# Encoder layer on eight cores: the V tiles of branch B are loaded from ScalarE's queue

### Which function is being tuned?

```python
def dilated_attention(q, k, v, slopes):   # branch B, groups (window, dilation) = (128,1), (512,4), (2048,16)
    for gi, (window, dil) in enumerate(B_GROUPS):
        def gather(t):                    # every dil-th position forms one subsequence
            ...
        o, lse = banded_attention(gather(q)[:, :, :, None], gather(k), gather(v),
                                  slopes[gi][:, None], window // (2 * dil), dil)
        ...
    weights = jax.nn.softmax(jnp.stack(lses), axis=0)
    return jnp.einsum('gnsh,gnshd->nshd', weights, jnp.stack(outs))

def encoder_layer(x, mem, ...):
    h = rms_norm(x, g_mix)
    proj = h @ w_in                       # q, k, v of branches A and B, q of M, gate logits
    ...
    gates = jax.nn.sigmoid(gate_logits.reshape(n, s, N_BRANCH, D_MODEL) + b_gate)
    x = x + jnp.sum(gates * y_br, axis=2) @ w_out
    h2 = rms_norm(x, g_mlp)
    return x + jnp.square(jax.nn.relu(h2 @ w_up)) @ w_down
```

### What was edited?

The function that loads one V tile keeps its waits and its DMAs, but is called by the program of ScalarE at the same item of the plan, where the program of the sync engine called it before. Two helpers move with it.

```diff
+        def v_load(eng, q, ti):
+            kind, g, r, p0, S2 = tiles[ti]
+            i2, d = ti % RV, B_DIL[g]
+            q.wait_ge(s_pv, n_a if ti < RV else tile_final[ti - RV] + 1)
+            if kind == "R":
+                ring_landed(q, s_vst, NTT)
+                for kc in range(2):
+                    src = VB[2, 2048 * kc:2048 * (kc + 1), :].rearrange("(a rr) c -> a rr c", rr=16)[:, r:r + 2, :]
+                    eng.dma_start(out=vsl[i2][:, 2 * kc:2 * kc + 2, :], in_=src).then_inc(s_bv[i2], 16)
+                return
...
+            ring_landed(q, s_vst, NTT * (3 - g))
+            eng.dma_start(out=vsl[i2][:, c_lo:c_hi, :], in_=rows(k0, k1).rearrange("(kc a) c -> a kc c", a=128)
+                         ).then_inc(s_bv[i2], 16)
+            for k0, k1, a0, kc in vparts:
+                eng.dma_start(out=vsl[i2][a0:a0 + 64, kc, :], in_=rows(k0, k1)).then_inc(s_bv[i2], 16)
...
@@ scalar_program
+                elif kind == "vload":
+                    v_load(act, q, key[0])
...
@@ sync_program
-            def v_load(ti):
...
-                elif kind == "vload":
-                    v_load(key[0])
```

More of the change, by code:

```diff
@@ L838, in build_program, with strided, key_span @@
         gate_no = {fills[n]: k for k, n in enumerate(gates)}
+        def strided(rows, lo, hi, d, r):
+            return rows[lo * d + r:(hi - 1) * d + r + 1:d, :]
+        def key_span(ti):
+            kind, g, r, p0, S2 = tiles[ti]
+            return p0 - 64, p0 + 320, NT // B_DIL[g]
+        def v_load(eng, q, ti):
+            kind, g, r, p0, S2 = tiles[ti]
+            i2, d = ti % RV, B_DIL[g]
[6 more added lines that the diff above has]
+                return
+            k_lo, k_hi, Ls = key_span(ti)
+            vparts = []
+            if k_lo < 0:
+                vparts += [(0, 64, 0, 0), (0, 64, 64, 0)]
+            if k_hi > Ls:
+                vparts += [(Ls - 64, Ls, 0, 2), (Ls - 64, Ls, 64, 2)]
+            rows = lambda k0, k1: VB[g, k0 * d + r:(k1 - 1) * d + r + 1:d, :]
+            c_lo, c_hi = (1 if k_lo < 0 else 0), (2 if k_hi > Ls else 3)
+            k0, k1 = k_lo + 128 * c_lo, k_lo + 128 * c_hi
+            ring_landed(q, s_vst, NTT * (3 - g))
[3 more added lines that the diff above has]
+                eng.dma_start(out=vsl[i2][a0:a0 + 64, kc, :], in_=rows(k0, k1)).then_inc(s_bv[i2], 16)
         def tensor_program():
@@ L1586, in qa_load @@
                 sp.dma_start(out=qta[i][:], in_=QA[qt * QTA:(qt + 1) * QTA, :], transpose=True).then_inc(s_qa[i], 16)
[L1588 to L1593, removed]
             def kq_load(ti):
```

### What did one profiled run look like?

One profiled execution on the slowest core, in us unless ns is written; L12 is line 12 of the kernel. 1 busy time (PEld: TensorE's weight loads), 2 busy tenths in 40 slices (PEclk: granted clock), 3 DMA queues, 4 the chain that ended last, 5 costly groups with the idle time before them and its releaser, 6 DMA issues.

```text
span 2519.4 us, 43186 instructions; the slowest of 8 cores (2505.1 to 2519.4 us)
## 1 busy us (share of the span) xinstructions
PE 2425.5 (96%) x13936; PEld 1157.9 (46%) x13936; DVE 1244.5 (49%) x2087; ACT 979.0 (39%) x2120; POOL 557.4 (22%) x625
## 2 busy tenths in 40 slices
PE   5999999999999899999988999979999999999999
PEld 3554444444444455555543444434444444444444
DVE  3775666666554366555657888511221313122231
ACT  4665555557676655665530111311111202111120
POOL 3662051600000132333336666200000000000000
PEclk9999999999999999999999999989999999999999
DMA  7785667767868998899989999892020111202010
GB/s 176 182 194 98 126 126 151 151 132 110 136 111 174 188 217 181 187 234 212 229 203 310 321 319 307 213 178 84 9 76 34 51 57 28 84 9 75 27 41 34
DMA packets 377646, 363.76 MB, mean 144 GB/s; under 512 B 228884, under 2 KB 319252, under 8 KB 374580
## 3 DMA queue, kind: packets, MB, share of 16 engines
q1 hardware_dynamic: 340692, 288.10, 43.8%
q0 software_dynamic: 36736, 72.89, 17.5%
HBM read 222.43 MB, written 141.62 MB: 144 GB/s over the span
## 4 chain that ended last, share of the span: by engine, by line
PE 83%; DMA 6%; ACT 3%; issue 3%; DVE 2%; SPq 2%; POOL 0%; another core or an unknown queue 0%; ACTq 0%; DVEq 0%; POOLq 0%
PE p_b L1109 18%; PE p_b L1098 17%; PE p_b L1035 14%; PE p_b L1061 10%; PE p_b L1058 7%; PE p_b L1073 6%; PE p_b L912 4%; PE p_b L1085 4%; PE p_b L865 3%; DMA t_wup<-sWU 1%; DVE t_stb L1290 1%; DMA t_wt<-w_in 1%; DMA t_xt<-x 1%; DMA t_vsl<-sVB 1%; SPq L1621 1%
## 5 line engine op out<-in xcount | busy, mean ns | idle before, releaser
L1035 PE MATMUL p_b<-t_wt,t_hT 128*128 128x512 bf16 x2048 | 449.7, 380 | 9.9 <-DMA t_wt<-w_in 9.9
L1098 PE MATMUL p_b<-t_h2Tt,t_wup 128*128 128x512 bf16 x2048 | 447.8, 381 | 9.8 <-DMA t_wup<-sWU 9.8
L1109 PE MATMUL p_b<-t_wdn,t_upT 128*128 128x512 bf16 x2048 | 446.3, 381 | 7.5 <-DMA t_wdn<-w_down 7.5
L1256 ACT ACTIVATE t_rl<-p_b 128x512 f32<-128x512 f32 x256 | 152.7, 597 | 698.4 <-PE p_b L1098 696.7
L1061 PE MATMUL p_b<-t_hT,t_wt 128*128 128x512 bf16 x1536 | 364.7, 383 | 8.8 <-ACT t_tgb L1223 8.8
L1098 PEld LDWEIGHTS p_b<-t_h2Tt,t_wup 128*128 128x128 bf16 x2048 | 201.2, 98 | 255.0 <-issue 16.3
L1453 DVE TENSOR_TENSOR t_upT<-t_rl 128x512 bf16<-128x512 f32 x256 | 177.0, 692 | 283.1 <-ACT t_rl L1256 283.1
L1109 PEld LDWEIGHTS p_b<-t_wdn,t_upT 128*128 128x128 bf16 x2048 | 201.0, 98 | 251.5 <-issue 11.7
L1035 PEld LDWEIGHTS p_b<-t_wt,t_hT 128*128 128x128 bf16 x2048 | 200.0, 98 | 246.7 <-issue 14.0
L1459 DVE TENSOR_TENSOR t_x<-p_b,t_x 128x512 f32<-128x512 f32 x64 | 44.3, 692 | 402.7 <-PE p_b L1109 402.7
L1290 DVE TENSOR_REDUCE t_stb<-t_sqb 128x4 f32<-128x512 f32 (+2 forms) x292 | 182.0, 635 | 74.8 <-ACT t_sqb L1143 69.0
(11 more groups left out here) (102 smaller groups left out, 2533.7 us busy)
## 6 DMA issues: line engine op xcount, KB each, us to landing
sGT<-t_gob POOLq DMA_DIRECT2D x192, 128.0 KB, 5.0
t_gr<-sGT SPq DMA_DIRECT2D x64, 384.0 KB, 11.2
t_xt<-x SPq DMA_DIRECT2D x32, 512.0 KB, 6.7
t_xr<-x SPq DMA_DIRECT2D x32, 512.0 KB, 10.8
y<-t_xr SPq DMA_DIRECT2D x32, 512.0 KB, 9.2
t_x<-y SPq DMA_DIRECT2D x32, 512.0 KB, 4.2
y<-t_x SPq DMA_DIRECT2D x32, 512.0 KB, 2.8
sKB<-t_sst SPq DMA_DIRECT2D x96, 128.0 KB, 3.0
```

Of the source, the lines that this page charges most:

```text
L1035: h = pe.matmul(bank[b][:, 0:n], lhsT=src[:, kc, 128 * u.s:128 * u.s + 128], rhs=w[:, kc, 0:n], start=kc == 0, stop=kc == 7)
L1098: h = pe.matmul(bank[b][:, :], lhsT=wup[:, kc, c * 128:(c + 1) * 128], rhs=h2Tt[t % 2][:, kc, :], start=kc == 0, stop=kc == 7)
L1109: h = pe.matmul(bank[b][:, :], lhsT=upT[:, c, s * 128:(s + 1) * 128], rhs=wdn[:, c, half * 512:(half + 1) * 512], start=c == 0, stop=c == 31)
L1256: act.activation(out=rl[n % 2][:], in_=bank[n % 3][:, :], func=AF.Relu).then_inc(s_relu, 1)
```

### How long did it take before?

| what | value |
|---|---|
| lowest of three timed runs | 2525.71 us |
| the profiled execution: its time | 2520.49 us |
| the profiled execution: span of its slowest core (core 2) | 2519.4 us |
| spans of the 8 cores | 2505.1 to 2519.4 us |
| PE busy, whole span | 2425.5 us (96%) |
| ACT busy, whole span | 979.0 us (39%) |
| 1060 to 1127 us (branch B): PE, ACT busy, DMA share | 65.05 us, 40.82 us, 1.00 |
| 1127 to 1250 us (branch B): PE, ACT busy, DMA share | 123.00 us, 64.88 us, 1.01 |
| 1250 to 1345 us (end of branch B): PE, ACT busy, DMA share | 80.00 us, 29.28 us, 0.88 |

### What was predicted before the run?

The prediction took TensorE to bound branch B and summed 2525.7 - 3.6 (waits for V) + 3.5 (edge tiles delaying the tanh) to about 2525 us, no change. Its range was 2510 to 2552 us.

### What happened to the run time?

The edit cost 0.68% of the run time.

| | kernel before | changed kernel |
|---|---|---|
| undisturbed runs | 2523.65, 2525.0, 2525.71 us | 2541.7, 2542.15, 2548.1, 2549.49 us |
| profiled execution: time | 2520.49 us | 2542.15 us |
| spans of the 8 cores | 2505.1 to 2519.4 us | 2518.8 to 2541.1 us |
| branch B, from its first to the merge's first product, mean of 8 cores | 438.5 us | 454.3 us |

The ratio of the changed kernel to the kernel before is 1.0068, with a 95% interval of 1.0045 to 1.0092: some 17 us slower (2525 x 0.0068), small but clear of the noise; the medians of the runs in the table lie 20 us apart, which is a ratio inside that interval. A fifth run of the changed kernel took 2741.38 us in the state of a lowered clock and is left out.

What follows compares the result with a forecast made beforehand.

Steps and rivals of the forecast that it cites:

- TensorE bounds branch B: Branch B, TensorE: busy for all 123 us from 1127 to 1250 us, so it sets the time there.
- an earlier V gives back 3.6 us at most: Branch B, TensorE: three waits for a V load, 3.6 us in all, the most to be gained directly.
- A free V buffer costs ScalarE no wait: ScalarE, branch B: the exp just before needs scores made after the buffer's last product, so the wait costs nothing.
- most of the issues fit into its idle time: ScalarE, idle about half of branch B: a load of 0.4 to 1.05 us fits before the tanh.
- Ten tiles at an edge: ScalarE before the tanh: loads with edge pieces take 1.55 us, over by 0.35 us, ten times: 3.5 us lost.
- A slack of 1.2 us: ScalarE, between a tanh ending at 1062.89 and the reuse of its bank at some 1064.1: 1.2 us left.
- The strongest slower case: V issues block ScalarE when DMA engines are full: 96 us lost, 2621 us; slower by over 2% had chance 0.11.
- The sync engine is freed of 84 issues: Sync engine: 84 issues fewer, but TensorE never waits there for Q or K, so nothing that ends last is shortened.
- the sum of 2525.7 - 3.6 + 3.5: Whole kernel: the V wait gained and the edge tiles' cost cancel, about 2525 us, taken as no change.
- the 2%: Whole kernel: a time within 2% of the kernel before, given a chance of 0.87.

### Why was the prediction right in its gain and wrong in its sum?

The main cause of the 17 us: the V loads left the queue of the transposing Q and K loads while the DMA engines were full (a share of 0.99 in the mean of branch B), and with that everything in flight lands later. The same packets take 8% more of the engines' time (443.4 to 478.9 us of 16 engines), K lands after 7.6 instead of 5.8 us in the median, the gate stores land later too, and TensorE waits for K (0.0 to 5.4 us) and for masks (0.6 to 6.5 us). Three experiments show that it is this and not ScalarE's lost time. With V left on the sync engine and 84 copies of 0.63 us put on ScalarE instead, the time didn't change (ratio 1.0001, from 0.9983 to 1.0019). With V issued by GpSimd, branch B lasted 455.6 us, as with ScalarE (454.3 us; 438.5 us before). With the gate stores cut to one row, which takes 25 MB from the DMA engines, branch B lasted 433.3 us with V on the sync engine and 433.6 us with V on ScalarE. That the later landings make the loss is read from the traces: the new waits are for things that the DMA engines deliver or hold up. Whether the slower packets or the lost order weighs more is not shown.

Point by point:

- *TensorE bounds branch B, and an earlier V gives back 3.6 us at most.* Right: the wait for V went from 3.5 to 0.0 us in the mean of the cores.
- *A free V buffer costs ScalarE no wait, and most of the issues fit into its idle time.* Right: an issue took 0.37 to 0.65 us in the median, 1.35 us at most, on the slowest core (3.17 us at most on any). The wait for the tanh went from 3.8 to 4.8 us.
- *Ten tiles at an edge, with three loads of V instead of one, cost 3.5 us through the tanh.* Not seen: the run with the copies on ScalarE put more work at the same places, 0.63 us a piece, and the wait for the tanh rose from 3.8 to 4.1 us. A slack of 1.2 us read at one place was taken for all.
- *The strongest slower case: issues that block on ScalarE, 2.0 us lost at each of 48 tiles, 2621 us.* It did not come. One issue of a plain load took 3.17 us on ScalarE, as one had taken 3.23 us on the sync engine, but over eight cores only 5 of 672 took more than 1.5 us. What held the sync engine's queue regularly was the transposing load (up to 8.5 us each in one stretch of four), and those stayed there.
- *The sync engine is freed of 84 issues, and as TensorE never waits there for Q or K, this shortens nothing.* This is the step that failed. It looked at what the issues cost and at who waits now, and held the transfers themselves to be unchanged, so that the term for later Q, K and gate transfers stood at nothing. The DMA share in the table of the kernel before was 1.00 and 1.01 in branch B; whatever makes packets slower there ends on TensorE as soon as the slack of K and of the gate stores is used up. In place of that nothing, branch B grew by 15.8 us, although the 3.5 us for V were gained: 11.4 us of waits, and some 4.4 us of TensorE's work at a granted clock that fell in the waiting stretches (0.95 and 0.97 in the mean, 1.00 before, on core 3).

So the sum of 2525.7 - 3.6 + 3.5 lacked its largest term; the runs took 2541.7 to 2549.5 us. They lie within the stated 2510 to 2552 us and within the 2%, but no term of the sum and no named rival leads there: that the range holds them is luck.

The Trainium skill (DMA: Bandwidth & Descriptors, Issuing engines are not separate DMA queues) says that DMAs started by different engines run on the same 16 DMA engines and interleave, and that several issuing engines save only the issue time. The trace agrees with the first: the three queues together held 101% of the 16 engines. The second is where a measurement differs: here a second issuing engine did not merely fail to save, it cost 17 us.

What stays open: why the packets take longer, and how the 17 us divide between slower packets and the lost order. Putting V ahead of Q and K on one queue, with Q and K two steps later, cost 11 us without slower packets (2534.1 x 0.0045; 8.3 us in branch B), so late K loads alone can do much of the damage. Making Q and K wait for V did not separate the two, as it hardly changed the time of a packet and put K back further. Nor does being in flight together measure the loss: a transposing load was in flight for 80% of the V loads' flight already in the kernel before, for 97% in the changed kernel, but for only 84% with V issued by GpSimd, which lost as much (from the issues and landings of the eight cores).

### What carries over to other kernels?

Here the move to a less busy engine's queue gave back the wait for V, 3.5 us, and cost 17 us in the end. With the DMA share near 1.00 it gave up an order that suited the kernel, and everything that was in flight landed later, also what the change didn't touch. Before such a move, look at who comes next behind the transfers, not only at who waits now. TensorE never waited for K in the profile before, and yet K had almost no slack; that the five gate buffers had little could be read there, as VectorE waited 9.0 us for gate stores on core 3. If more must be got out of such a stage, lower what the DMA engines have to do: with 25 MB of gate stores cut away, branch B lasted 433.3 and 433.6 us and no longer cared which queue V was in.

### What did the runs show of the hardware?

- The same packets took 8% more of the DMA engines' time (443.4 to 478.9 us of 16 engines) when plain loads of 1 KB rows left the queue of the transposing loads for ScalarE's: packets of 64 to 1023 bytes went from 27 to 29 ns, rows of 1 KB from 58 to 69 ns. Through GpSimd's software queue, with fewer and larger packets for V, the sum was 477.9 us and the packets of 64 to 1023 bytes took 30 ns. The prediction had held the transfers unchanged. With the DMA share at 0.84 to 0.86 in branch B it was still 3.5% (370.9 to 383.9 us), and cost the kernel nothing there.
- An issue of a transposing load held the sync engine's queue for 1.2 to 10.5 us on core 3 of the changed kernel, an issue of a plain load held ScalarE for 0.37 us in the median and 3.17 us at most over the eight cores.
- 49 us of extra work on ScalarE inside branch B, between exps and tanhs that TensorE depends on, cost nothing that could be measured.
